# Input weights and x loaded and split in halves, and three moves in ScalarE's order

## The edit

`w_kv` is loaded in four transfers instead of two, and x blocks 0, 1 and 2 in two halves each along the contracted dimension, in an interleaved order; ScalarE and VectorE split them in that order, and TensorE adds the first half of tiles 0, 1 and 2, then the second half of each. `WARM_UP` goes from 27 to 12. On ScalarE, the copy of the query latent `zq` moves ahead of `square_own`, the copies of z of tiles 5 and 6 each move ahead of one squaring of rows (`square_rows(0)` and, for tile 5, also `square_rows(1)`; `square_rows(2)` for tile 6), and `zT_high(4)` ahead of `square_rows(6)`.

```diff
--- before.py
+++ after.py
@@ -129,6 +129,7 @@
 
 BLOCKS = [(0,), (1,), (2,), (3,), (4,), (5,), (6, 7, 8)]
 N_BLOCKS = len(BLOCKS)
+IN_PIECES = 3
 BLOCK_W = [(META if 0 in tiles else 0) + sum(rows_of(t) for t in tiles) for tiles in BLOCKS]
 
 
@@ -138,10 +139,8 @@
 
 def x_pieces(b):
 
-    if b == 0:
-        return [(slice(KT // 2 * i, KT // 2 * (i + 1)), slice(0, OWN)) for i in range(2)]
-    if b == 1:
-        return [(slice(KT // 2 * i, KT // 2 * (i + 1)), columns_of(1)) for i in range(2)]
+    if b < IN_PIECES:
+        return [(slice(KT // 2 * i, KT // 2 * (i + 1)), slice(0, BLOCK_W[b])) for i in range(2)]
     return [(slice(0, KT), columns_of(t)) for t in BLOCKS[b]]
 
 
@@ -423,10 +422,11 @@
 
         cols_landed = sem("cols_landed")
         tables_landed = sem("tables_landed")
-        w_kv_landed = [sem(f"w_kv_landed{i}") for i in range(2)]
+        w_kv_landed = [sem(f"w_kv_landed{i}") for i in range(4)]
         w_k_landed = sem("w_k_landed")
         w_v_landed = sem("w_v_landed")
         x_landed = [sem(f"x_landed{b}") for b in range(N_BLOCKS)]
+        x_half_landed = [sem(f"x_half_landed{i}") for i in range(2 * IN_PIECES)]
         x_own_landed = sem("x_own_landed")
         x_rows_landed = [sem(f"x_rows_landed{i}") for i in range(len(x_rows))]
         raw_landed = [sem(f"raw_landed{i}") for i in range(N_RAW)]
@@ -584,7 +584,7 @@
         SPLIT_WITH_HEADS = [(n, half) for n in range(T_OUT, T_FFN) for half in range(2)]
         SQ_ON_DVE = (5,)
         GROUP_ORDER = range(POOL_GROUPS - 1, -1, -1)
-        WARM_UP = 27
+        WARM_UP = 12
         MIXED_BANKS = (1, 2)
         H2_BANKS = (3, 4, 6, 7)
 
@@ -650,15 +650,29 @@
                 sp.dma_start(x_rows[i][0:n, :], io["x_rows"][P * (t - 1):P * (t - 1) + n, :])\
                   .then_inc(x_rows_landed[i], 16)
 
+            def load_w_kv(i, part):
+                k = slice(2 * part, 2 * part + 2)
+                sp.dma_start(w_kv[i][2][:, k, :], io["w_kv"][i][:, k, :]).then_inc(w_kv_landed[2 * i + part], 16)
+
+            def load_x_half(b, half):
+                k = slice(KT // 2 * half, KT // 2 * (half + 1))
+                sp.dma_start(x_parts[b][2][:, k, :], io[f"x{b}"][:, k, :])\
+                  .then_inc(x_half_landed[2 * b + half], 16)
+
             def load_x(b):
                 sp.dma_start(x_parts[b][2][:, :, :], io[f"x{b}"]).then_inc(x_landed[b], 16)
 
-            sp.dma_start(w_kv[0][2][:, :, :], io["w_kv"][0]).then_inc(w_kv_landed[0], 16)
+            load_w_kv(0, 0)
             sp.dma_start(cols[:, :], io["columns"]).then_inc(cols_landed, 16)
-            load_x(0)
-            sp.dma_start(w_kv[1][2][:, :, :], io["w_kv"][1]).then_inc(w_kv_landed[1], 16)
-            load_x(1)
-            load_x(2)
+            load_x_half(0, 0)
+            load_w_kv(0, 1)
+            load_x_half(1, 0)
+            load_x_half(2, 0)
+            load_w_kv(1, 0)
+            load_x_half(0, 1)
+            load_w_kv(1, 1)
+            load_x_half(1, 1)
+            load_x_half(2, 1)
             load_x(3)
             load_x(4)
             load_x(5)
@@ -880,6 +894,11 @@
                              scale=cols[:, C_ATTN + k:C_ATTN + k + 1])\
                     .then_inc(*((pool_hi_ready, 1) if k + 1 < KT // 2 else (w_hi_ready, 1)))
 
+            def split_x_half(b, half):
+                a.wait_ge(x_half_landed[2 * b + half], 16)
+                k, c = x_pieces(b)[half]
+                a.activation(x_parts[b][0][:, k, c], x_parts[b][2][:, k, c], ACT.Copy).then_inc(x_hi_ready, 1)
+
             def split_x(b):
                 a.wait_ge(x_landed[b], 16)
                 for k, c in x_pieces(b):
@@ -887,10 +906,10 @@
                         x_parts[b][0][:, k, c]
                     a.activation(hi, x_parts[b][2][:, k, c], ACT.Copy).then_inc(x_hi_ready, 1)
 
-            def split_w_kv(i):
-                a.wait_ge(w_kv_landed[i], 16)
+            def split_w_kv(i, part):
+                a.wait_ge(w_kv_landed[2 * i + part], 16)
                 a.wait_ge(cols_landed, 16)
-                for k in range(KT // 2):
+                for k in (2 * part, 2 * part + 1):
                     c = C_ATTN + KT // 2 * i + k
                     a.activation(w_kv[i][0][:, k, :], w_kv[i][2][:, k, :], ACT.Copy, scale=cols[:, c:c + 1])\
                         .then_inc(w_kv_hi_ready, 1)
@@ -942,11 +961,16 @@
 
             a.wait_ge(pad_ready, 1)
             a.activation(r2[:, :], ss[:, 0:1], ACT.Sqrt)
-            split_w_kv(0)
-            split_x(0)
-            split_w_kv(1)
-            split_x(1)
-            split_x(2)
+            split_w_kv(0, 0)
+            split_x_half(0, 0)
+            split_w_kv(0, 1)
+            split_x_half(1, 0)
+            split_x_half(2, 0)
+            split_w_kv(1, 0)
+            split_x_half(0, 1)
+            split_w_kv(1, 1)
+            split_x_half(1, 1)
+            split_x_half(2, 1)
             split_x(3)
             take_z(0)
             take_z(1)
@@ -961,14 +985,14 @@
             take_z(4)
             zT_high(1)
             split_w_kvb()
-            square_own()
-            square_rows(0)
             a.wait_ge(w_used, T_Q + 2)
             a.activation(zq[:, :], ps[:, 4, 0:Q_RANK], ACT.Copy).then_inc(zq_taken, 1)
+            square_own()
+            take_z(5)
+            square_rows(0)
             square_rows(1)
-            take_z(5)
+            take_z(6)
             square_rows(2)
-            take_z(6)
             zT_high(2)
             a.wait_ge(zqT_done, 1)
             a.activation(zqT_hi[:, :, :], ps[:, 5, 0:Q_RANK].rearrange("p (k c) -> p k c", k=3), ACT.Copy)\
@@ -980,8 +1004,8 @@
             square_rows(4)
             take_z_meta()
             zT_high(3)
+            zT_high(4)
             square_rows(6)
-            zT_high(4)
             for half in range(2):
                 h = slice(4 * half, 4 * half + 4)
                 a.wait_ge(*((q_done, 1) if half == 0 else (w_used, T_QB + 2)))
@@ -1282,11 +1306,18 @@
             d.memset(q_r[3 * ROPE:3 * ROPE + 1, :, :].bitcast(F32), 1.0).then_inc(q_ones_ready, 1)
             d.wait_ge(cols_landed, 16)
 
-            def low_w_kv(i):
-                for k in range(KT // 2):
+            def low_w_kv(i, part):
+                for k in (2 * part, 2 * part + 1):
                     hi, lo, raw = (part[:, k, :] for part in w_kv[i])
                     d.wait_ge(w_kv_hi_ready, KT // 2 * i + k + 1)
                     low_gained(lo, raw, hi, C_ATTN + KT // 2 * i + k).then_inc(w_kv_lo_ready, 1)
+
+            def low_x_half(b, half):
+                hi, lo, raw = x_parts[b]
+                k, c = x_pieces(b)[half]
+                d.wait_ge(x_hi_ready, IN_PIECES * half + b + 1)
+                d.tensor_tensor(lo[:, k, c], raw[:, k, c], hi[:, k, c].bitcast(F32), ALU.subtract)\
+                    .then_inc(x_lo_ready, 1)
 
             def low_x(b):
                 hi, lo, raw = x_parts[b]
@@ -1336,11 +1367,16 @@
                                 [:, :, 0:s.stop - s.start], zT_hi[:, :, s].bitcast(F32), ALU.subtract)\
                     .then_inc(zT_lo_ready, 1)
 
-            low_w_kv(0)
-            low_x(0)
-            low_w_kv(1)
-            low_x(1)
-            low_x(2)
+            low_w_kv(0, 0)
+            low_x_half(0, 0)
+            low_w_kv(0, 1)
+            low_x_half(1, 0)
+            low_x_half(2, 0)
+            low_w_kv(1, 0)
+            low_x_half(0, 1)
+            low_w_kv(1, 1)
+            low_x_half(1, 1)
+            low_x_half(2, 1)
             low_x(3)
             z_stats(0)
             z_stats(1)
@@ -1706,8 +1742,7 @@
 
                 n, b = rows_of(t), block_of(t)
                 c = columns_of(t)
-                if t >= 2:
-                    pe.wait_ge(x_lo_ready, t + 3)
+                pe.wait_ge(x_lo_ready, IN_PIECES + t + 1)
                 if t >= 4:
 
                     pe.wait_ge(z_taken, t - 3)
@@ -1724,13 +1759,24 @@
                     return
                 for k in range(KT):
                     w_h, w_l, _ = w_kv[k // 4]
-                    if t <= 1:
-                        pe.wait_ge(x_lo_ready, 2 * t + k // 4 + 1)
-                    if t == 0:
-                        pe.wait_ge(w_kv_lo_ready, k + 1)
                     last = passes(ps[0:n, z_bank(t), 0:KVZ], x_h[:, k, c], x_l[:, k, c], w_h[:, k % 4, :],
                                   w_l[:, k % 4, :], k == 0, k == KT - 1)
                 last.then_inc(z_done, 1)
+
+            def z_half(t, half):
+
+                c = columns_of(t)
+                x_h, x_l, _ = x_parts[t]
+                pe.wait_ge(x_lo_ready, IN_PIECES * half + t + 1)
+                w_h, w_l, _ = w_kv[half]
+                for k in range(KT // 2):
+                    i = KT // 2 * half + k
+                    if t == 0:
+                        pe.wait_ge(w_kv_lo_ready, i + 1)
+                    last = passes(ps[:, z_bank(t), 0:KVZ], x_h[:, i, c], x_l[:, i, c], w_h[:, k, :], w_l[:, k, :],
```

(9 more changed lines are left out.)

## The computation

```python
h = concat([meta_tokens (16), x (1024)])                 # (1040, 1024), float32
z = rms_norm(h, attn_norm_g) @ w_in                      # split into u_pool 512, c_q 384, c_kv 256, k_rope 32
y_pool = multiscale_pool(u_pool, ...)
q  = rms_norm(c_q)  @ w_q_b                              # 8 heads x (64 + 32)
kv = rms_norm(c_kv) @ w_kv_b                             # 8 heads x (64 + 64)
y_mla = causal_attention(norm, rope of q and k, v)
h = h + concat([y_pool, y_mla]) @ w_out
g = rms_norm(h, ffn_norm_g)
h = h + (silu(g @ w_gate) * (g @ w_up)) @ w_down         # 2816 wide
```

## The kernel as it stood

| | us |
|---|---|
| time, median of 3 runs | 240.32 (239.94 to 240.43) |
| the profiled execution's own time | 241.95 |
| its span, slowest core (core 7) | 240.4 |
| spans of the other seven cores | 237.4 to 237.7 |
| TensorE busy | 228.8 (95%) |
| VectorE busy | 191.9 (80%) |
| ScalarE busy | 174.6 (73%) |
| mean granted clock, core 7 / others | 0.991 / 0.997 to 1.0 |

### Its profile

One profiled execution on the slowest core, in us unless ns is written; L12 is line 12 of the kernel. 1 busy time (PEld: TensorE's weight loads), 2 busy tenths in 40 slices (PEclk: granted clock), 3 DMA queues, 4 the chain that ended last, 5 costly groups with the idle time before them and its releaser, 6 DMA issues.

```text
span 240.4 us, 3653 instructions; the slowest of 8 cores (237.4 to 240.4 us)
## 1 busy us (share of the span) xinstructions
PE 228.8 (95%) x1304; PEld 197.8 (82%) x1304; DVE 191.9 (80%) x309; ACT 174.6 (73%) x252; POOL 69.9 (29%) x78
## 2 busy tenths in 40 slices
PE   6999995999988999999999999999999999999994
PEld 6999995997767886889998777688888888888982
DVE  1676994787998999979997358899969959969682
ACT  2776948978799477598987579989659469388530
POOL 3000034019959786036574990000000000000000
PEclk9999999799999999999999999999999999999999
DMA  6999998973000460897500699999999999999302
GB/s 172 281 318 356 294 335 270 303 218 141 0 0 3 129 266 0 293 290 292 179 0 0 165 323 294 323 349 354 333 342 346 346 345 343 343 349 369 147 0 87
DMA packets 10289, 55.90 MB, mean 232 GB/s; under 512 B 1408, under 2 KB 1664, under 8 KB 5152
## 3 DMA queue, kind: packets, MB, share of 16 engines
q1 hardware_dynamic: 10240, 55.67, 68.9%
q0 software_dynamic: 32, 0.00, 0.0%
HBM read 55.15 MB, written 0.52 MB: 232 GB/s over the span
## 4 chain that ended last, share of the span: by engine, by line
PE 70%; DMA 9%; ACT 6%; SPq 6%; DVE 5%; issue 3%; ACTq 0%
PE ps L1694 17%; PE ps L1695 17%; PE ps L1696 17%; DMA x_own<-in_x_own 9%; PE ps L2052 4%; PE ps L2039 3%; SPq L654 2%; PE ps L1914 2%; ACT w_hi L866 2%; SPq L670 1%; PE ps L1995 1%; PE ps L1992 1%; PE ps L1996 1%; PE ps L1855 1%; PE ps L2151 1%
## 5 line engine op out<-in xcount | busy, mean ns | idle before, releaser
L1259 DVE TENSOR_TENSOR w_lo<-w_raw,w_hi 128x2048 fp32r<-128x2048 f32 x31 | 70.0, 2303 | 7.6 <-ACT w_hi L866 7.6
L866 ACT ACTIVATE w_hi<-w_raw 128x2048 fp32r<-128x2048 f32 (+2 forms) x45 | 72.9, 1659 | 1.7 <-DMA w_raw<-in_w 1.7
L812 POOL TENSOR_TENSOR w_lo<-w_raw,w_hi 128x1024 fp32r<-128x1024 f32 (+1 forms) x17 | 35.4, 2097 | 24.0 <-ACT w_hi L866 24.0
L1694 PE MATMUL ps<-w_hi,gT_hi 128*128 128x512 f32 (+1 forms) x96 | 36.6, 382 | 0.3 <-DVE w_lo L1259 0.3
L1696 PE MATMUL ps<-w_hi,gT_lo 128*128 128x512 f32 (+1 forms) x96 | 35.9, 374 | 0.0
L1695 PE MATMUL ps<-w_lo,gT_hi 128*128 128x512 f32 (+1 forms) x96 | 35.9, 374 | 0.0
L1694 PEld LDWEIGHTS ps<-w_hi,gT_hi 128*128 128x128 f32 x96 | 18.1, 188 | 4.6 <-DVE w_lo L1259 1.2
L1696 PEld LDWEIGHTS ps<-w_hi,gT_lo 128*128 128x128 f32 x96 | 18.0, 188 | 3.4
L1695 PEld LDWEIGHTS ps<-w_lo,gT_hi 128*128 128x128 f32 x96 | 18.1, 188 | 3.1
L1694 PE MATMUL ps<-w_kv_hi,x_hi 128*128 128x288 f32 x56 | 17.5, 313 | 0.1
L1219 ACT ACTIVATE actT_hi<-ps 128x512 fp32r<-128x512 f32 (+1 forms) x6 | 3.4, 563 | 19.6 <-PE ps L2151 19.6
(11 more groups left out here) (242 smaller groups left out, 570.2 us busy)
## 6 DMA issues: line engine op xcount, KB each, us to landing
w_raw<-in_w SPq DMA_DIRECT2D x39, 1024.0 KB, 15.1
x_rows<-in_x_rows SPq DMA_DIRECT2D x7, 512.0 KB, 6.0
x_raw<-in_x SPq DMA_DIRECT2D x5, 512.0 KB, 12.2
w_raw<-in_w SPq DMA_DIRECT2D x3, 768.0 KB, 15.9
w_kv_raw<-in_w_kv SPq DMA_DIRECT2D x2, 576.0 KB, 6.5
x_raw<-in_x SPq DMA_DIRECT2D x1, 1104.0 KB, 20.2
x_raw<-in_x SPq DMA_DIRECT2D x1, 576.0 KB, 6.3
w_k_raw<-in_w_kvb SPq DMA_DIRECT2D x1, 512.0 KB, 23.1
```

The source lines that it names most:

```text
L812: pool.tensor_tensor(w_lo[s][:, c], w_raw[s][:, c], w_hi[hi_slot(n)][:, c].bitcast(F32), ALU.subtract).then_inc(w_lo_on_pool, 1)
L866: last = a.activation(w_hi[hi_slot(n)][:, c], w_raw[s][:, c], ACT.Copy, scale=gain)
L1259: last = d.tensor_tensor(w_lo[s][:, 0:w], w_raw[s][:, 0:w], w_h[:, 0:w].bitcast(F32), ALU.subtract)
L1694: pe.matmul(out, l_h, r_h, start=first, stop=False)
```

## Timing with the edit

Change in run time: +0.79%.

The changed kernel is slower, by less than one per cent but clear of the noise: 242.79 us median where the kernel before takes 240.32; the ratio of the runs is 1.0079, 95% interval 1.0057 to 1.0101. (Executions in which two or more cores ran at a mean granted clock of 0.93 or less are left out of every ratio and every mean here.) The granted clock is given as a share of full speed.

The account below looks back on a forecast made before the run. The prediction took core 7, held by ScalarE, as the slowest core, with the 2.7 us gap to the next bounding the gain. Timed runs being 1.6 us below the profile, it took 240.3 - 1.5 = 238.8 us, range 237.4 to 240.8.

Parts of the forecast that it names:

- core 7 waits 2.41 us at 41 us: TensorE's z4 and z5 transposes await ScalarE's tile 5 copy; removing this saves about 2.4 us plus 1.5 us of clock.
- the 2.7 us between core 7 and the next core: Gap between the slowest and next core spans in the profile, taken as the bound on the gain.
- its chain to the norm factors moves up by only 0.5 to 1.5 us: ScalarE's chain on core 7: 2 us of 3.9 survive there; other cores gain 0 to 0.5 us.
- The front: z start near 7.5 instead of 10.60 us; about no gain, as z2 and z3 transposes await ScalarE's copy at 26.65.
- The rival: TensorE, 2 to 3 us ahead, idles before 26.65; clock falls, all cores lose about 1.5 us: 241.3 us; slower 0.18.

## Afterwards

### Why the prediction was wrong

Forecast were 238.8 us and a chance of 0.67 of faster; measured 242.79 us for 240.32, a ratio of 1.0079.

The main cause of the 0.79% is a sum of two, each measured alone. ScalarE's new order, with everything else as before, took 1.0035 (1.0018 to 1.0052) of the time before: cores were 0.94 us longer in the mean. The transfers in parts, the products by halves and the 12 warm-up products, with ScalarE's old order, took 1.0052 (1.0032 to 1.0071): the slowest core was 1.00 us later. 0.44 us of that is there on the slowest core at full clock too, from inputs that arrive later, and the rest goes with dips of the clock. The two add to 0.87%. Point by point:

- **The gain was taken from one core of one execution.** The prediction read that core 7 waits 2.41 us at 41 us and then runs at a granted clock of 0.75, and let 1.5 us of that become a gain in the time. The reading was right, and the changed kernel has no such wait (it copies z of tile 5 at 36.79 us, right behind the square of x_own). But the wait came from a transfer: x_own was squared at 37.10 us on core 7, after 2.42 us of waiting for it, and at 33.44 to 34.61 us on the other seven. And its mark, a low clock, was hardly ever there: in 216 other core spans of the kernel before, on three chips, one had a mean clock under 0.995. Two warnings stood in the numbers. Seven of eight cores had no such wait and spanned 237.4 to 237.7 us. And the timed runs were 1.6 us below the profiled one, so most of the 2.7 us between core 7 and the next core was not in them; the prediction named both numbers and took 1.5 us all the same. This step failed, and with it the sign.
- **"ScalarE has the same work in all, so its chain to the norm factors moves up by only 0.5 to 1.5 us."** This failed too. The prediction spoke of the copy of z of tile 5 and passed over another move, the high part of the last z columns ahead of the square of a block of x's rows. That high part needs transposes which TensorE makes only after the first half of the queries. ScalarE, in order, stands idle 1.21 us for them, and the square which used to fill the time (1.06 us) comes behind. With ScalarE's order changed alone, the norm factors came 0.86 us later instead of 0.5 to 1.5 us sooner. That this one of the four moves carries the loss is read from the trace (an estimate of 0.86 us in the changed kernel, 0.92 us with ScalarE's order alone) and from one run on the same chip: with the other moves kept and this one undone, cores at full clock were 0.28 us above before. On two other chips undoing it gained 0.1 us.
- **"The front gives about nothing."** The front is the start of z: finer transfers, products by halves, a shorter warm-up. Wrong by the sign: alone it takes 1.0052 of the time. Part of it is the transfers. The DMA engines move less: 274 GB/s in the first 24 us for 283 with whole transfers, so x_own's square begins 0.6 us later and cores at full clock are 0.48 us longer. The Trainium skill ("DMA: Bandwidth & Descriptors", section "Why small descriptors are slow (HBM only)") states a fixed overhead of about three cycles for each packet beside one cycle for each 32 bytes; as an estimate, halving packets of 4.6 KB (576 KB over 128 partitions) would add 2% to the transfers that are cut, less than the 3% that was measured over the whole 24 us. So the trace agrees in direction only, and what else slows the queue is not shown.
- **The rival came true in part.** It said: "TensorE, 2 to 3 us ahead, stands idle before 26.65 on every core, and the clock falls", all lose 1.5 us, 241.3 us; slower had a chance of 0.18. TensorE does wait 1.0 to 2.6 us near 28 us for the copy of z of tile 3, on seven of eight cores, and on a third of the cores (18 of 48, not all) the granted clock falls, there or near the first products (0.73, 0.50 and 0.92 in three windows of 2 us on one core). With 27 warm-up products in the changed kernel, which take away the early wait, 10 of 32 cores still fell; with products that nothing reads put into the late wait as well (on another chip) none of 24 did, and none of 32 when the last high part of z was also put back. Each of the six executions of the changed kernel has a core that fell. Their slowest core is at 240.5 us in the mean, where the slowest at full clock is at 239.5 us. That 1 us is not all clock, since a core with late inputs also waits longer, and the kernel with these fillers was no faster for having no dips (1.0087 of the time before, for 1.0088 without them). The rival had no part for ScalarE's order, and so its 241.3 us was too low as well. The Trainium skill ("TensorE: Matmul & The Clock Gate", section "HAM oscillation — how this bites in real kernels") tells of the same: a wait for data between stretches of products lets the clock fall, and the next stretch starts at the lower one. The trace agrees (0.73, 0.50, 0.92 on core 4 behind a wait of 1.8 us), though not on every core: one that waited 2.64 us stayed at 1.00.

What stays open: the two shares were measured on one chip, and the whole change on that chip was not. On another chip, with the dips filled, undoing the move of the last high part gained only 0.1 us per core. The rows of x landed later there and ScalarE waited for them instead (1.30 us on one core); from their landings 0.4 us was to be expected, so part of this is not explained. Most of the loss there lies elsewhere, by the trace in later inputs, and what makes one chip's inputs later than another's was not tried. The order of the loads was changed together with their size, and a shorter warm-up in the kernel before, alone, was not tried either.

### What to carry to other kernels

Before a wait of the slowest core is turned into a gain, look whether the other cores have it; where seven of eight don't, look for what came late on that core (here one transfer) before you count on it. When an instruction moves up in the list of an in-order engine, find what it waits for and when that arrives: moved ahead of work that was filling the wait, it costs up to that work's whole duration, and less where that work's own inputs are late. And an engine that gets ahead of a transfer-bound stage gains nothing and pays for the idle time: here TensorE began z 2 us sooner, waited 1 to 2.6 us further on, and a third of the cores lost clock there or at the first products.

### What the runs showed of the hardware

- The same wait of TensorE is followed by a dip of the clock on one core and not on another: in the changed kernel's profile 1.80 us was followed by 0.73 and 0.50 on one core, and 2.64 us passed at 1.00 on another. With whole transfers behind a warm-up of 12 products the waits were 2.4 to 4.3 us, and all eight cores of the profile fell to 0.50.
- Where in the kernel a dip falls, and how long it lasts, decides its price. In the changed kernel's profile cores 1 and 7 had theirs between 8 and 16 us and spanned 239.5 and 239.3 us, as cores without one; core 4 had one there and another at 28 to 34 us and spanned 241.4 us. With whole transfers the early dips went on to 16 to 20 us, and the cores spanned 240.1 to 243.0 us.
- The same bytes in parts of half the size, and in another order, moved at 274 instead of 283 GB/s over the first 24 us, though only the first 2.8 MB were cut. With the parts made whole again and the order put back they moved at 282.
